# Routing chain moved forward, scatter with a row bound, and half of the experts' down projection in three terms, in a one-core encoder layer

**Profile.** The page is one execution under the profiler, slowest core; times in us unless marked ns, Lnnn a source line. Parts: engine busy times, 40 slices in busy tenths (PEclk is TensorE's granted clock), DMA queues, the critical chain, the costliest instruction groups (busy, mean ns, idle before and its releaser), DMA issues.

```text
span 2065.4 us, 27670 instructions
## 1 busy us (share of the span) xinstructions
PE 1908.8 (92%) x8297; PEld 1261.3 (61%) x8297; DVE 1115.8 (54%) x1905; ACT 820.6 (40%) x1396; POOL 454.8 (22%) x395
## 2 busy tenths in 40 slices
PE   5999989997998999998998969999999999999991
PEld 3464647564464447886674437777777777777770
DVE  6784525234353225104321567777777777777764
ACT  3014323233344011215302115666665665666654
POOL 6300000101001221000002412333333333333340
PEclk9999999998999999999999989999999999999996
DMA  6210000000024003302202169999999999999976
GB/s 206 82 41 21 1 21 21 1 1 1 0 103 163 31 31 102 102 1 108 82 0 82 61 234 336 355 335 362 318 379 337 366 333 359 330 336 338 331 226 212
DMA packets 100731, 348.51 MB, mean 169 GB/s; under 512 B 17191, under 2 KB 47003, under 8 KB 75712
## 3 DMA queue, kind: packets, MB, share of 16 engines
q1 hardware_dynamic: 77632, 278.33, 35.1%
q0 software_dynamic: 21888, 65.19, 13.5%
q10 hardware_dynamic: 1152, 4.19, 0.5%
HBM read 301.38 MB, written 60.82 MB: 175 GB/s over the span
## 4 chain that ended last, share of the span: by engine, by line
PE 64%; DMA 23%; DVE 5%; ACT 4%; issue 3%; SPq 1%; POOLq 0%; POOL 0%; ACTq 0%; DVEq 0%
DMA acc<-arena,idx_out 20%; PE psum L849 14%; PE psum L1188 8%; PE psum L1003 5%; PE psum L1208 5%; PE psum L1050 4%; PE psum L905 4%; PE psum L878 3%; PE psum L937 3%; PE psum L1101 3%; PE psum L1039 3%; PE psum L822 3%; PE psum L1080 1%; PE psum L1173 1%; PE psum L1094 1%
## 5 line engine op out<-in xcount | busy, mean ns | idle before, releaser
L1966 DVE TENSOR_TENSOR gu_lo<-gu_w,gu_hi 128x1024 fp32r<-128x1024 f32 x296 | 342.7, 1220 | 148.4 <-ACT gu_hi L1507 148.4
L1507 ACT CAST gu_hi<-gu_w 128x1024 fp32r<-128x1024 f32 x296 | 289.0, 1059 | 34.4 <-DVE arena L1868 32.8
L849 PE MATMUL psum<-arena 128*128 128x512 f32 (+1 forms) x640 | 283.0, 602 | 9.7 <-issue 3.2
L1208 PE MATMUL psum<-arena 128*128 128x512 f32 x592 | 273.7, 605 | 1.2 <-ACT arena L1530 1.2
L1188 PE MATMUL psum<-gu_hi,xgT_hi 128*128 128x512 f32 x592 | 237.7, 402 | 2.4 <-DVE xgT_lo L1956 2.3
L1188 PE MATMUL psum<-gu_hi,xgT_lo 128*128 128x512 f32 x592 | 231.7, 391 | 0.0
L1188 PE MATMUL psum<-gu_lo,xgT_hi 128*128 128x512 f32 x592 | 231.5, 391 | 0.0
L849 PEld LDWEIGHTS psum<-arena 128*128 128x128 f32 (+1 forms) x640 | 120.5, 190 | 164.3 <-issue 159.4
L795 POOL DMA_INDIRECT acc<-arena,idx_out x74 | 128.2, 1733 | 407.5 <-DMA acc<-arena,idx_out 347.6
L1653 DVE TENSOR_REDUCE negm<-psum 128x1 f32<-128x256 f32 (+7 forms) x128 | 84.1, 672 | 187.2 <-PE psum L909 187.0
L1537 ACT COPY arena<-psum 128x1024 f32<-128x1024 f32 x74 | 75.1, 1015 | 269.6 <-PE psum L1208 158.9
(11 more groups left out here) (271 smaller groups left out, 2847.4 us busy)
## 6 DMA issues: line engine op xcount, KB each, us to landing
gu_w<-in_exp_wg SPq DMA_DIRECT2D x65, 1024.0 KB, 8.5
gu_w<-in_exp_wu SPq DMA_DIRECT2D x65, 1024.0 KB, 9.2
arena<-in_exp_wd SPq DMA_DIRECT2D x65, 1024.0 KB, 9.7
h_res<-arena SPq DMA_DIRECT2D x16, 512.0 KB, 2.6
arena<-h_res SPq DMA_DIRECT2D x16, 512.0 KB, 7.5
arena<-in_xkv SPq DMA_DIRECT2D x8, 1024.0 KB, 7.6
arena<-in_w_in SPq DMA_DIRECT2D x12, 512.0 KB, 6.0
arena<-in_x SPq DMA_DIRECT2D x8, 512.0 KB, 5.8
```

The costliest lines, as they stand in the source:

```text
L849: mm = nc.tensor.matmul(dst[0:m, HALF * half:HALF * half + HALF], w[:, k, c0:c0 + m], hT[:, k, HALF * half:HALF * half + HALF], start=(k = ...
L1208: mm = nc.tensor.matmul(wide[1][:, HALF * c:HALF * c + HALF], hT_exp[:, b, k, :], wd_w[b][:, k, HALF * c:HALF * c + HALF], start=(k == 0), ...
L1507: nc.scalar.copy(gu_hi[b][:, q // 2, U * (q % 2):U * (q % 2) + U], gu_w[b][:, q // 2, U * (q % 2):U * (q % 2) + U]).then_inc(gu_rounded, 1)
L1966: nc.vector.tensor_tensor(gu_lo[b][:, q // 2, cols_q], gu_w[b][:, q // 2, cols_q], gu_hi[b][:, q // 2, cols_q].bitcast(F32), ALU.subtract) ...
```

**Timings so far.**

| what | value |
|---|---|
| median of 3 runs | 2069.77 us (2062.89 to 2074.45) |
| profiled execution, its own time | 2067.25 us |
| its span in the profile | 2065.4 us |
| TensorE busy | 1908.8 us, 92% of the span |
| VectorE busy | 1115.8 us, 54% |
| ScalarE busy | 820.6 us, 40% |
| chain of waits: TensorE, DMA | 64%, 23% |
| of the chain, the scatter `acc<-arena,idx_out` | 20% |
| DMA moved | 348.51 MB |
| split of weights on VectorE, L1966, 128x1024 | x296, mean 1220 ns |
| rounding of weights on ScalarE, L1507, 128x1024 | x296, mean 1059 ns |
| load of a down weight, from issue to landing | 9.7 us |

**Task.**

```python
scores = jax.nn.sigmoid(xf @ router_w)
choice = scores + router_bias
group_score = lax.top_k(choice.reshape(t, 8, 8), 2)[0].sum(-1)
_, gidx = lax.top_k(group_score, 4)
...
_, eidx = lax.top_k(choice, 6)
gate = jnp.take_along_axis(scores, eidx, axis=1)
gate = gate / gate.sum(-1, keepdims=True) * 2.5
...
def expert_block(args):
    rows, g, e = args
    xb = x_pad[rows]
    hb = jax.nn.silu(xb @ wg[e]) * (xb @ wu[e])
    return (hb @ wd[e]) * g[:, None]
...
routed = jnp.zeros((t + 1, d)).at[buf_tok].add(yb.reshape(npad, d))[:t]
shared = (jax.nn.silu(xf @ sg) * (xf @ su)) @ sd
return routed + shared
```

**Modification.**

- The transposes of the router's logits go ahead of the shared expert's four projections on TensorE, the ranking products go behind the second of them, and the transposes of the block table behind the third. VectorE finishes the table first, and makes the gates, one-hots and frames of the first two blocks ahead of the eight sums of the shared expert. The rounding and split of the first weights and rows is done between those sums.
- `hs` (the shared expert's hidden rows) moves to the slot of the down weight of stream 0, whose first load now waits for the last of the eight tiles. The stores of `acc` are waited for one by one.
- The scatter gets `bounds_check=S - 1`, as the gather had: rows that only pad a block are not written.
- The first k-step (128 of 256) of the down projection is done in three fp32r terms. ScalarE rounds `wd_hi` and `hT_hi`, VectorE subtracts for `wd_lo` and `hT_lo`, in every block.

```diff
@@ GpSimd @@
+            for n in range(5):
+                pool.wait_ge(acc_stored[n], 64 if n == 4 else 16)
...
                 pool.indirect_dma_start(acc[:, :], bass.IndirectOffsetOnAxis(ap=idx_out[:, b:b + 1], axis=0),
-                                        y_exp[:, b, :], None, compute_op=ALU.add).then_inc(scattered, 16)
+                                        y_exp[:, b, :], None, bounds_check=S - 1, oob_is_err=False,
+                                        compute_op=ALU.add).then_inc(scattered, 16)
@@ SyncE @@
+            for b in (1, 0):
+                e = sp.value_load(...)
                 if b == 0:
-                    sp.wait_ge(idx_ready, 2)
+                    sp.wait_ge(mix_full, 3 * NT)
                 load_expert_down(e, b)
@@ TensorE @@
+            transposes(c, [... logitsT ...])
             for n in range(4):
                 transposed_projection(wide[(IT_SH + n) % 2], w, P * what[1]).then_inc(wide_full, 1)
-                if n == 0:
-                    transposes(c, [... logitsT ...])
+                if n == 1:
+                    pe.wait_ge(routed, 1)
+                    nc.tensor.matmul(obank, tri_b[:, :], sel, ...).then_inc(rank_full, 1)
+                    nc.tensor.matmul(sbank, ones_b[:, :], sel, ...).then_inc(rank_full, 1)
+                if n == 2:
+                    pe.wait_ge(blk_full, 1)
+                    nc.tensor.transpose(obank[0:1, 0:P], blk_exp[:, 0:1], ident[:, :])
...
+            for j in range(2):
+                frames_of_block(j, j + 1, j or None)
             for t in range(NT):
+                if t == 5:
+                    frames_of_block(0, 3, 2)
+                if t == 6:
+                    rows_transposed(0, 16, None)
                 ...  # four matmuls of the shared down projection
-            for j in range(3):
-                frames_of_block(j % 2, j + 1, j - 1 if j == 2 else None)
-            rows_transposed(0, 16, None)
...
                 for c in range(2):
-                    for k in range(2):
-                        mm = nc.tensor.matmul(wide[1][:, HALF * c:HALF * c + HALF], hT_exp[:, b, k, :],
-                                              wd_w[b][:, k, HALF * c:HALF * c + HALF],
-                                              start=(k == 0), stop=(k == 1))
+                    cols_c = slice(HALF * c, HALF * c + HALF)
+                    for n, (x, w) in enumerate(((hT_hi, wd_hi), (hT_hi, wd_lo), (hT_lo, wd_hi))):
+                        nc.tensor.matmul(wide[1][:, cols_c], x[:, b, :], w[b][:, cols_c], start=(n == 0), stop=False)
+                    mm = nc.tensor.matmul(wide[1][:, cols_c], hT_exp[:, b, 1, :], wd_w[b][:, 1, cols_c],
+                                          start=False, stop=True)
@@ ScalarE, hidden_copied @@
-                nc.scalar.copy(hT_exp[:, b], obank[:, 256 * b:256 * b + 256]
-                               .rearrange("p (k r) -> p k r", k=2)).then_inc(ht_copied, 1)
+                nc.scalar.copy(hT_hi[:, b, :], obank[:, 256 * b:256 * b + P])
+                nc.scalar.copy(hT_exp[:, b, 1, :], obank[:, 256 * b + P:256 * b + 2 * P]).then_inc(ht_copied, 1)
+                act.wait_ge(wd_loaded[b], 16 * i + 16)
+                nc.scalar.copy(wd_hi[b][:, :], wd_w[b][:, 0, :]).then_inc(wd_rounded, 1)
@@ VectorE @@
+            def split_down(b, i):
+                dve.wait_ge(ht_copied, 2 * i + b + 1)
+                nc.vector.tensor_tensor(hT_lo[:, b, :], obank[:, 256 * b:256 * b + P],
+                                        hT_hi[:, b, :].bitcast(F32), ALU.subtract).then_inc(ht_split, 1)
+                dve.wait_ge(wd_rounded, 2 * i + b + 1)
+                nc.vector.tensor_tensor(wd_lo[b][:, :], wd_w[b][:, 0, :], wd_hi[b][:, :].bitcast(F32),
+                                        ALU.subtract).then_inc(wd_split, 1)
...
                 one_hot(1 - b, e, count)
+                if down_of is not None:
+                    split_down(*down_of)
                 split_weights(1 - b, 2 * GU_PARTS * i + GU_PARTS * (b + 1), range(GU_PARTS))
...
+            for t in range(NT):
+                start_sum(t)
+                if t == 2:
+                    next_bases(3)
+                    first_one_hot(2)
+                if t == 5:
+                    first_frames(2)
+                if 3 <= t < 7:
+                    dve.wait_ge(acc_stored[t - 3], 16)
+                    split_weights(0, 0, (t - 3,))
+                if t == 6:
+                    split_rows(0, 0)
+            dve.wait_ge(acc_stored[4], 64)
```

More of the change, by code:

```diff
@@ L377, in build @@
         hs_ready = sem("hs_ready")
-        acc_stored = sem("acc_stored")
+        acc_stored = [sem(f"acc_stored{n}") for n in range(5)]
         h_stored = sem("h_stored")
@@ L394, in build @@
         idx_moved = sem("idx_moved")
+        ht_split, wd_rounded, wd_split = sem("ht_split"), sem("wd_rounded"), sem("wd_split")
         pool_pace, sp_pace = sem("pool_pace"), sem("sp_pace")
@@ L401, in build @@
         logitsT = probs_flat[0:N_EXP, 0:U]
-        hs = yT_flat[:, 6 * U:8 * U].rearrange("p (k s) -> p k s", k=2)
+        hs = qkv1[:, 4 * U:6 * U].rearrange("p (k s) -> p k s", k=2)
         hs_tmp = probs_flat[:, U:2 * U]
@@ L473, in build @@
         GU_PARTS = 4
+        RING = 42 * U + 64 + 640
+        wd_hi = [placed(f"wd_hi{n}", RING + n * W_SLOT, D) for n in range(2)]
+        wd_lo = [placed(f"wd_lo{n}", RING + n * W_SLOT + U, D) for n in range(2)]
+        hT_hi = placed("hT_hi", RING + 2 * W_SLOT + 4 * 64, 2, P)
+        hT_lo = placed("hT_lo", RING + 2 * W_SLOT + 4 * 64 + 2 * P, 2, P)
         V_SPLIT = 3
@@ L604, in _ @@
                     load_expert_half(e, b, n)
+            for b in (1, 0):
+                e = sp.value_load(table[0:1, STREAM1 * b:STREAM1 * b + 1], min_val=0, max_val=N_EXP - 1)
                 if b == 0:
-                    sp.wait_ge(idx_ready, 2)
+                    sp.wait_ge(mix_full, 3 * NT)
                 load_expert_down(e, b)
@@ L696, in residual @@
                 for t in range(NT):
-                    pool.wait_ge(ln_done, NT * ln + t + 1)
+                    pool.wait_ge(ln_done, NT * ln + t + 1 if staged else NT * ln + NT)
+                    if not staged and t % 4 == 0:
+                        pool.wait_ge(pt_full, CH_LN["2", t // 4] + KD)
                     if staged:
@@ L748, in _ @@
             residual(1, True)
-            pool.wait_ge(pt_full, CH_LN["2", 1] + KD)
             residual(2, False)
@@ L774, in _ @@
                 gather_rows(j % 2, slice(2 * (j // 2), 2 * (j // 2) + 1), j + 1)
-            pool.wait_ge(acc_stored, 16 * NT)
+            for n in range(5):
+                pool.wait_ge(acc_stored[n], 64 if n == 4 else 16)
             last_turn = pool.value_load(table[0:1, TURNS:TURNS + 1], min_val=MIN_TURNS - 1, max_val=MAX_TURNS - 1)
@@ L1113, in _ @@
             transposed_projection(wide[IT_ROUTE % 2], rw, 0, N_EXP, halves=(1,)).then_inc(wide_full, 1)
+            pe.wait_ge(wide_read, IT_ROUTE + 1)
+            c = CH_ROUTE
+            transposes(c, [(ptb[c % 2][:, N_EXP * t:N_EXP * t + N_EXP], logitsT[:, P * t:P * t + P])
+                           for t in range(NT)])
             pe.wait_ge(mix_read, 2 * NT)
+            sel = rs_selb.rearrange("p t e -> p (t e)")
             for n in range(4):
@@ L1119, in _ @@
                 transposed_projection(wide[(IT_SH + n) % 2], w, P * what[1]).then_inc(wide_full, 1)
-                if n == 0:
[L1121 to L1138, removed]
+                if n == 1:
+                    pe.wait_ge(routed, 1)
+                    pe.wait_ge(consts_ready, 7)
+                    nc.tensor.matmul(obank, tri_b[:, :], sel, start=True, stop=True).then_inc(rank_full, 1)
+                    nc.tensor.matmul(sbank, ones_b[:, :], sel, start=True, stop=True).then_inc(rank_full, 1)
+                if n == 2:
                     pe.wait_ge(blk_full, 1)
@@ L1141, in _ @@
                     nc.tensor.transpose(obank[0:1, P:2 * P], blk_exp[:, 1:2], ident[:, :]).then_inc(rank_full, 1)
-                if t >= 2:
-                    pe.wait_ge(mix_read, 2 * NT + t - 1)
-                for c in range(2):
-                    for k in range(2):
-                        mm = nc.tensor.matmul(wide[t % 2][:, HALF * c:HALF * c + HALF],
-                                              hs[:, k, P * t:P * t + P], wd_sh[:, k, HALF * c:HALF * c + HALF],
-                                              start=(k == 0), stop=(k == 1))
-                mm.then_inc(mix_full, 1)
             def frames_of_block(b, count, read):
@@ L1176, in _ @@
             pe.wait_ge(table_ready, 1)
-            pe.wait_ge(pt_copied, CH_MOE)
-            pe.wait_ge(mix_read, 3 * NT)
-            for j in range(3):
-                frames_of_block(j % 2, j + 1, j - 1 if j == 2 else None)
-            rows_transposed(0, 16, None)
+            for j in range(2):
+                frames_of_block(j, j + 1, j or None)
+            last = len(w_loads) - 1
```

(89 more changed lines are left out.)

**Estimate beforehand.** The prediction took TensorE to bound the loop, at 10.52 us a block with the scatter close behind. Savings of 20 us in the loop and 12 at its start, tail even, gave 2067 less 32, near 2035 us, range 2014 to 2062.

**After the run.** New time over old: 0.997, so close to no change.

The changed kernel takes 2061.7 us, median of 20 runs (2055.57 to 2071.8), against 2068.34 us of the kernel before in 20 runs (2062.25 to 2076.95). The ratio is 0.997, 95% interval 0.996 to 0.9981: about 7 us faster, where 32 us were predicted. The profiled execution took 2064.86 us, its span is 2063.1 us.

What follows compares the result with a forecast made beforehand.

Steps and rivals of the forecast that it cites:

- TensorE gives back 0.45 us a block: Loop, down projection: six fp32r matmuls at 1.37 us replace one k-step of 1.815 us; at most 33 us over 74 blocks.
- the bounded scatter falls to 7 or 8 us: Loop, scatter: with about 83 of 128 rows real, it falls to 7 or 8 us; DMA engines carry about 14 MB less.
- 10.2 to 10.3 us a block, 20 us saved in the loop: Loop of experts: a block takes 10.2 to 10.3 us instead of 10.52, saving 20 us.
- the scatter run close behind TensorE: Loop: scatters, each waiting for the one before, take 10.26 us each against TensorE's 10.52 us a block.
- for VectorE 10.0 us: Loop: VectorE's 7.8 us, wd_lo 1.2, hT_lo about 0.2 and gaps of about a microsecond make some 10.0 us a block.
- a loop that gets slower, by in-order engines with a late down weight: Loop, opposite case: 10.9 us a block, 28 us lost against 12 gained, 2083 us; slower given chance 0.08.
- 12 us saved at the loop's start: Loop's start: first gate and up near 1222 instead of 1237.30, then VectorE waits some 5 us for acc stores; 12 us saved.
- the tail is even: After the loop: a 2 us longer path to the last down projection is offset by two shorter scatters.

**Why the prediction was wrong.**

The prediction said 32 us faster, 20 of them in the loop of experts and 12 ahead of it. The kernel became about 7 us faster (ratio 0.997, interval 0.996 to 0.9981), by the traces all of it at the loop's start and end.

**The main cause: the three-term down projection took time off TensorE, but the loop did not follow, since the one chain of scatters and the added work of ScalarE and VectorE hold it.** With the down projection put back to f32, and all else of the change left in, the kernel took 2055.32 us (ratio 0.9941) and TensorE was busy for 400.00 us of 400. So that part of the change costs about 6 us, where the prediction had the loop give 20. The runs take the loss apart; differences are by the ratios:

- With the split of the down weight made once, ahead of the loop, instead of in every block, and so with no early wait for the weight, the kernel took 2052.24 us (0.9891) at 10.49 us a block. TensorE's work in a block is 10.20 us, so 21 us are missing over 72 blocks. The chain of waits from 1500 to 1900 us is 93.6% scatters there: each waits for the one before it, and in the changed kernel's trace one scatter with its hand-over took 11.2 us beside weight loads. This is the larger limit, and it was close behind TensorE already before the change, with 57.2% of the chain in the same stretch.
- With the split in every block, but from a tile that is always there, the kernel took 2058.13 us (0.9947), 11.6 us more. The 1.07 us on ScalarE and 1.23 us on VectorE lie in one row with the copy of the output that waits for the scatter, the rounding and split of the next gate and up weights and the split of rows. Before the change VectorE waited 80.3 us of 400 for ScalarE, which could absorb a late scatter; after it that wait is gone and TensorE waits 12.1 us for the split rows. That this is how the 11.6 us come about is read from the waits and not shown by a run of its own.
- With the split from the real weight (the changed kernel), 4.8 us more, which is not shown, as the intervals overlap.
- With two accumulators (the second is not added to the result) the scatters of the two streams no longer wait for each other, but the loads get slower, and the kernel took 2071.9 us (1.0011); with the fixed tile as well it took 2046.92 us (0.9862). The early need of the down weight costs 31 us there. In that last kernel all the added work fits into stretches of blocks of 10.20 us, so the work alone is not a bound: it costs where there is also a late transfer to absorb.

Step by step:

- **Predicted: TensorE gives back 0.45 us a block.** The mechanism was right and the size too large. The old down projection takes 3.63 us and the new one 3.30, so 0.33 us, and a block falls from 10.53 to 10.20 us: 24 us over 74 blocks at most, not 33. Six fp32r matmuls at the 0.228 us of a long run of them would be 1.37 us; in two groups of three they take 0.89 and 0.69, and the two f32 pairs 0.86 each.
- **Predicted: the bounded scatter falls to 7 or 8 us, since 83 of 128 rows are real.** This is the step that failed first. Bytes fell by 13.6 MB, packets stayed at 21888, and the median from issue to landing stayed at 10.1 us. Without the bound the kernel took 2068.89 us (0.9997), so the bound is worth about 6 us, but not by a shorter median.
- **Predicted: 10.2 to 10.3 us a block, 20 us saved in the loop.** Measured 10.628 against 10.575 in the two traces, 3.8 us lost. The prediction saw the scatter run close behind TensorE, at 10.26 us for one, and let it go by the step above. It added up each engine's own work in a block (for VectorE 10.0 us, though its terms of 7.8, 1.2, 0.2 and about 1 us make 10.2; VectorE was busy for 9.2) and asked which is longest, and not what each delay runs into once the slack is gone. It did name a loop that gets slower, by in-order engines with a late down weight; that is shown only with two accumulators, and the chain of scatters, which weighs most here, was not in it.
- **Predicted: 12 us saved at the loop's start.** Measured 7.8 us. The first gate and up came 17.4 us earlier, against the 15 that the prediction's numbers imply, but VectorE then waited 9.05 us for the last store of `acc` and not 5.
- **Predicted: the tail is even.** Measured 2.0 us shorter; the two last scatters took 6.28 and 2.73 us in the chain, where they took 7.57 and 5.94.

The Trainium skill (Perfetto Trace Analysis, section Identifying the Most-Contended Engine) says to optimize the most contended engine first. By its matmuls that was TensorE in this loop, 398.94 us busy of 400. By its weight loads, one of the section's measures for TensorE, it was at 287.75 of 400, no higher than VectorE at 295.67. The runs agree with TensorE as the first bound, as undisturbed blocks went from 10.53 to 10.20 us. But the next limit, the chain of scatters, lay only 0.04 us a block below TensorE's old pace (10.49 on average with the row bound, against 10.53), so taking 0.33 us off TensorE could yield little.

Three things stay open. That TensorE's 10.20 us would be reached with one accumulator and a cheaper scatter was not tried. Where in the loop the row bound saves time is not shown. And what the early wait for the down weight costs with one accumulator lies within the noise.

**What to carry to other kernels.**

Before work is moved off the engine that bounds a loop, find the next chain behind it and price that chain per turn: here a serial chain of DMAs, each waiting for the last, that did 10.49 us a block at best against TensorE's 10.53. Work that goes to engines that are idle for a quarter of the time need not be free when that idle time absorbs the lateness of a DMA (here it cost 11.6 us); look at who waits for whom in the traces, not at busy shares. And a conversion placed ahead of a matmul moves the need for its source earlier by the whole queue of the in-order engine that does it, so check the time from issue to landing against the new deadline.

**What the runs showed of the hardware that was not expected.**

- A row bound on an indirect scatter seems to leave one small packet for each skipped row: 3328 more packets under 512 B for 3328 rows that only pad a block, 21888 packets in the queue as before, and the same 10.1 us to landing with 13.6 MB less.
- An accumulating scatter of a block took 6.2 us where no gate and up weights were issued and 10.3 and 11.1 us next to such loads. With scatters of two streams in flight at once the median is 10.8 us and the load of a down weight goes from 11.0 to 11.9 us.
- One fp32r matmul of 128x512 takes 0.228 us in a run of 24 (5.47 us), and an f32 one 0.907 us (3.63 for four), at the full granted clock: four to one, so that three terms save a quarter of the f32 time and no more.
